# A decoder trunk layer on one core: the first projection unit of the norm stage cut into three ranges of 128 tokens, two weight blocks loaded between token tiles, weight splits moved ahead of masks

### Which function is being tuned?

```python
h = rmsnorm(x, g_pre)                       # x: 1024 prompt rows and 64 sample rows of 1024
s5_x, s5_z, rw_p, rw_z, pl_x, pl_z, gate_cols = jnp.split(h @ w_in, IN_SPLITS, axis=-1)
y_s5, n_re, n_im = s5_mix(s5_x, ...)        # diagonal state space branch
y_rw, n_shift, n_s = rwkv_mix(rw_p, ...)    # RWKV-7 branch
y_pl, n_buf = pool_mix(pl_x, ...)           # causal pooling branch
merged = gates[0] * u_s5 + gates[1] * u_rw + gates[2] * u_pl
return x + rmsnorm(merged @ w_o, g_post), n_re, n_im, n_s, n_shift, n_buf
```

### What does the change do?

The load of the norm's weight row moves ahead of token tile 2, and weight blocks 0 and 1 are loaded behind tiles 2 and 3, with block 2 behind tile 5. ACT writes the high parts of the blocks at tiles 2, 4 and 6 (before: 3, 5 and 6), after the tile's own high part. POOL builds the first half of the level masks, then the low part of block 0, the pair masks, the low part of block 1, the second half of the level masks, the low part of block 2 and then the other masks. TensorE computes the first unit of block 0 as three ranges of 128 tokens, one as soon as its token tile is split, each with all 24 products; so it counts as three pieces of 24 matmuls with 128 columns in place of four pieces of six with 384. The pieces are placed behind earlier tiles.

```diff
@@ phase_start
                 sp.dma_start(e.xt[:, t, :], io["x_prompt"][0, t * P:(t + 1) * P, :]).then_inc(e.x_loaded[t], 16)
-                if t == 2:
+                if t == 1:
                     sp.dma_start(e.gpre_row[:, :], io["norm_pre"].to_broadcast((P, D))).then_inc(e.g_loaded, 16)
-            load_w(sp, io, e, 0)
+                if t in (2, 3):
+                    load_w(sp, io, e, t - 2)
@@ Setup.gpsimd
-        for h0 in (0, C):
+        def level_masks(h0):
...
+        level_masks(0)
         lo(0)
...
         lo(1)
+        level_masks(C)
+        lo(2)
@@ phase_norm, SP
-                    if t < XR + 2:
-                        load_w(sp, io, e, t - XR + 1)
+                    if t == XR:
+                        load_w(sp, io, e, 2)
@@ ACT
-                    if t == 3:
-                        split(0)
                     if t >= 2:
                         hi(t - 2)
-                    if t in (5, 6):
-                        split(t - 4)
+                    if t in (2, 4, 6):
+                        split(t // 2 - 1)
@@ POOL
                 setup.gpsimd(pool, lo)
-                lo(2)
@@ TensorE
+                def first_rows(t):
+
+                    pe.wait_ge(lo_done, 2 * (t + 1))
+                    pe.wait_ge(e.w_lo, 1)
+                    at = slice(t * P, t * P + P)
+                    for k in range(KT):
+                        mm = split_mm(pe, e.proj_ps[0][:, at], e.whi[0][:, k], e.wlo[0][:, k], e.h_hi[:, k, at], e.h_lo[:, k, at], k == 0, k == KT - 1)
+                    if t == 2:
+                        mm.then_inc(e.p_mm, 1)
+
                 def first_unit(piece):
-                    u, part = divmod(piece, PIECES)
+                    if piece < 3:
+                        first_rows(piece)
+                        return
+                    u, part = divmod(piece + 1, PIECES)
...
-UNITS_AFTER = (0, 0, 0, 0, 1, 3, 5, 7, 12)
+UNITS_AFTER = (0, 0, 0, 2, 4, 6, 8, 10, 11)
```

More of the change, by code:

```diff
@@ L168, in gpsimd @@
                 select(v, b - 1, [[2 * b, C // (2 * b)], [0, b]], -1)
-        ch.wait()
+            ch.wait()
+        level_masks(0)
         lo(0)
```

### Where does the old version spend its time?

The page is one execution under the profiler, slowest core; times in us unless marked ns, Lnnn a source line. Parts: engine busy times, 40 slices in busy tenths (PEclk is TensorE's granted clock), DMA queues, the critical chain, the costliest instruction groups (busy, mean ns, idle before and its releaser), DMA issues.

```text
span 1356.6 us, 32202 instructions
## 1 busy us (share of the span) xinstructions
PE 1301.9 (96%) x14024; PEld 1191.4 (88%) x14024; DVE 780.9 (58%) x1518; ACT 440.8 (32%) x783; POOL 398.2 (29%) x406
## 2 busy tenths in 40 slices
PE   5999999999999999999999999999999989899997
PEld 5898999999989989989998989999986689798885
DVE  6496837454536557382746647383634549889222
ACT  7222122232425234252524334252524431123211
POOL 7228648371220313022131313022110043144000
PEclk9999999999999999999999999999997999999999
DMA  8341444334612212131222213131124485465211
GB/s 236 85 132 27 120 131 113 89 100 118 171 49 79 80 55 87 57 99 60 70 74 81 74 45 99 61 86 60 47 102 163 118 263 167 119 191 190 93 70 39
DMA packets 167725, 139.08 MB, mean 103 GB/s; under 512 B 34143, under 2 KB 156688, under 8 KB 167456
## 3 DMA queue, kind: packets, MB, share of 16 engines
q1 hardware_dynamic: 157314, 119.69, 30.0%
q10 hardware_dynamic: 10270, 17.32, 4.2%
HBM read 91.36 MB, written 42.34 MB: 99 GB/s over the span
## 4 chain that ended last, share of the span: by engine, by line
PE 73%; DVE 11%; ACT 6%; issue 3%; DMA 2%; ACTq 1%; POOL 1%; SPq 0%; DVEq 0%
PE f_ps L365 11%; PE f_ps L367 10%; PE f_ps L366 10%; PE q L2322 8%; PE proj_ps L365 4%; PE proj_ps L367 4%; PE proj_ps L366 4%; PE q L367 2%; PE q L366 2%; PE q L365 2%; DVE early L2035 2%; PE q L2335 2%; PE f_ps L2212 2%; ACT L1425 2%; PE q L2372 1%
## 5 line engine op out<-in xcount | busy, mean ns | idle before, releaser
L365 PE MATMUL f_ps<-h_hi,fw_hi 128*128 128x384 f32 (+1 forms) x968 | 332.8, 344 | 7.1 <-DVE early L2031 2.7
L367 PE MATMUL f_ps<-h_hi,fw_lo 128*128 128x384 f32 (+1 forms) x968 | 316.0, 326 | 0.0
L366 PE MATMUL f_ps<-h_lo,fw_hi 128*128 128x384 f32 (+1 forms) x864 | 281.5, 326 | 0.0
L1351 POOL TENSOR_TENSOR fw_lo<-fw,fw_hi 128x1024 fp32r<-128x1024 f32 x46 | 110.0, 2392 | 560.3 <-ACT fw_hi L1410 560.0
L365 PEld LDWEIGHTS f_ps<-h_hi,fw_hi 128*128 128x128 f32 x968 | 181.5, 188 | 20.2 <-issue 5.4
L367 PEld LDWEIGHTS f_ps<-h_hi,fw_lo 128*128 128x128 f32 x968 | 181.8, 188 | 0.0
L366 PEld LDWEIGHTS f_ps<-h_lo,fw_hi 128*128 128x128 f32 x864 | 162.4, 188 | 1.7 <-issue 1.7
L1425 ACT ACTIVATE f_out<-f_ps 128x384 f32<-128x384 f32 (+1 forms) x108 | 51.0, 473 | 276.2 <-PE f_ps L367 272.5
L1840 DVE TENSOR_TENSOR t_m<-t_m,q 128x256 f32<-128x256 f32 (+1 forms) x66 | 27.6, 418 | 165.8 <-PE q L2322 165.8
L365 PE MATMUL proj_ps<-h_hi,fw_hi 128*128 128x384 f32 (+1 forms) x336 | 114.7, 341 | 1.6 <-PEq L231 1.1
L367 PE MATMUL proj_ps<-h_hi,fw_lo 128*128 128x384 f32 (+1 forms) x336 | 111.4, 332 | 0.0
(11 more groups left out here) (450 smaller groups left out, 2872.5 us busy)
## 6 DMA issues: line engine op xcount, KB each, us to landing
fw<-in_w_in_dram SPq DMA_DIRECT2D x50, 512.0 KB, 4.4
projected<-f_out SPq DMA_DIRECT2D x72, 192.0 KB, 2.3
f_out<-projected SPq DMA_DIRECT2D x48, 192.0 KB, 2.7
projected<-proj_out SPq DMA_DIRECT2D x16, 544.5 KB, 4.5
raw<-projected SPq DMA_DIRECT2D x7, 838.5 KB, 6.7
projected<-f_out SPq DMA_DIRECT2D x36, 160.0 KB, 1.8
branch_z<-projected ACTq DMA_DIRECT2D x8, 544.0 KB, 5.9
xt<-in_x_prompt_dram SPq DMA_DIRECT2D x8, 512.0 KB, 5.7
```

Of the source, the lines that this page charges most:

```text
L365: pe.matmul(out, whi, xhi, start=first, stop=False)
L366: pe.matmul(out, whi, xlo, start=False, stop=False)
L367: return pe.matmul(out, wlo, xhi, start=False, stop=last)
L1351: pool.tensor_tensor(wlo[:, g % 2], wst[:, g % 2], whi[:, g % 2].bitcast(F32), ALU.subtract).then_inc(fw_lo, 1)
```

### How fast was the old version?

| | |
|---|---|
| median of 3 runs | 1358.68 us (1355.55 to 1359.3) |
| the profiled execution: time / span | 1358.42 us / 1356.6 us |
| granted TensorE clock, mean of the span | 0.986 |
| TensorE matmul, busy | 1301.9 us (96%) |
| DVE / ACT / POOL, busy | 780.9 / 440.8 / 398.2 us |
| share of the chain that ended last | PE 73%, DVE 11%, ACT 6% |

### What happened to the run time?

The kernel now needs 0.72% more time.

The changed kernel takes 1368.04 us (median of 6 runs, 1365.76 to 1370.15) against 1358.66 us before (6 runs, 1355.55 to 1361.03): ratio 1.0072, 95% interval 1.0053 to 1.0091, so 9.4 us slower. The profiled execution spans 1368.2 us (1369.89 us timed). The page has TensorE busy for 1308.5 us (1301.9 before) in 14072 matmuls (14024 before), and the mean granted clock is 0.978 (0.986 before). The two means don't compare: the profile of the kernel before has 1.00 from 10 to 45 us, although its matmuls of 384 columns start 0.32 us apart until 29 us, as they do in the changed kernel where 0.50 was granted (at 57 us), and 0.17 us apart behind that. So the clock of the kernel before is read from the spacing of its matmuls.

What follows compares the result with a forecast made beforehand. TensorE was taken to bound the kernel, in the norm stage too from 23.3 us on. Terms 1.7 + 1.5 + 1.6 - 1.5 gave 3.3 us sooner at the hand-over, mostly reaching the end: 1355.4 us, range 1351.5 to 1359.5.

Steps and rivals of the forecast that it cites:

- The price of the short matmuls: Block 0's first unit on TensorE: 72 matmuls of 128 columns replace 24 of 384, a loss put at 1.5 us.
- The step that failed in sign: TensorE in the norm stage: work without a gap raises the clock some 3 us sooner, worth about 1.5 us.
- The start of the projection work: Norm stage: first range starts at 19.7 us, not 23.3 us; 3.6 us lead less 1.9 us of overtaken transposes.
- TensorE's wait of 1.62 us for block 2's low part: Norm stage: TensorE's idle time for block 2's low part goes, a gain of 1.6 us.
- The forecast's way to the other side: Norm stage: 48 low-clock short matmuls delay tile 4 by 9 us, DVE and ACT limit; 1363 us, slower 0.09.

### Why was the prediction wrong?

The changed kernel takes 1368.0 us where 1355.4 us were forecast, with a range that ended at 1359.5 us: 9.4 us slower in place of 3.3 us faster. The main cause is that cutting the first unit into ranges of 128 tokens made 72 short matmuls that TensorE starts no closer than 0.213 us apart at the low clock level, and that the clock, which had fallen in a wait ahead of them, stayed low through most of them: the unit took 13.4 us of TensorE's time in place of 6.6 us. With the ranges undone and the rest kept, the kernel took 1358.7 us (ratio to the kernel before 1.002); with the ranges and their places alone it took 1363.8 us (1.0062). The second cause is a start that is 4.85 us later; with the new load order alone the kernel took 1359.3 us (1.0024).

Point by point:

- The price of the short matmuls was the mis-sized term. The forecast put the loss at 1.5 us, between the 4.3 us of 24 long matmuls at the high level and 7.2 us for 72 short ones at 0.1 us. It was 6.8 us: in the changed kernel the first 48 start 0.213 us apart and take 10.3 us, the last 24 take 3.1 us more, where the unit took 6.6 us before. The forecast took the high level's price for all 72, although it let them start at 19.7 us and had the clock rise only some 3 us sooner than before, so at about 26 us. Here a matmul with a new stationary block (the operand that is loaded ahead of it and held) cost about the same with 128 as with 256 columns: cut into 256 and 128 tokens, the 256-column matmuls also started 0.213 us (0.117 us at the high level) apart, and that kernel took 1354.9 us, 0.22% under the kernel before. That the floor is the load of the stationary block is argued from its sizes, and not shown by a run. The Trainium skill ("TensorE: Matmul & The Clock Gate", section LDWEIGHTS) gives the columns of the stationary block over 1.2 GHz for such a load, an estimate of 0.107 us for 128; in the trace such loads start 0.111 us apart at the high level, close to it, and 0.213 us apart, twice that, at the low one; the record of a single load is longer than the estimate at both (0.19 and 0.33 us), and neighbours overlap.
- The step that failed in sign is the clock. The forecast took it that work without a gap raises the clock, here some 3 us sooner, worth 1.5 us. In the changed kernel the clock was already high at tile 2's transposes (1.06 us) and fell in the 3.27 us in which TensorE then waited for tile 3 (its transposes took 1.94 us). TensorE worked without a gap from 24.2 us, with short matmuls from 25.8 us, and still the clock was granted at 0.58 of full speed over 30 to 40 us; it rose near 38 us, against 29 us before. With the old load order in the changed kernel it stayed at 0.50 for all 72 short matmuls. Ten unused matmuls of 384 columns put into that wait ran at the high level themselves, left 1.46 us of wait, and the clock stayed high from there on; the kernel went from 1361.8 to 1355.7 us: that is the number that shows what the low clock cost.
- The start of the projection work was forecast at 19.7 us, 3.6 us earlier than before. It came at 25.8 us, 2.4 us later. Of these 6 us, 4.85 us are the start block: the forecast looked at which load comes first, and not at what SP needs to issue one behind a weight load (3.62 us), while all engines wait for SP at the block's end. In the kernel before with the new load order alone, and the last two of these loads issued behind the block's end, the engines began at 5.07 us and the time was that of the kernel before (ratio 0.9988, 0.9973 to 1.0002). The Trainium skill ("DMA: Bandwidth & Descriptors", section Issuing engines are not separate DMA queues) calls the sequencer's time to start a DMA usually small relative to the DMA itself; the measured 3.62 us is against a median of 5.2 us to landing for such a tile, so it isn't small here. The rest is ACT, which writes block 0's high part ahead of tile 3's square: tile 3's transposes wait 3.27 us, the wait in which the clock fell.
- TensorE's wait of 1.62 us for block 2's low part went, as forecast. The new order of splits and masks alone made the kernel 0.26% faster (0.11 to 0.41%): this part was right, and the two others buried it.
- The forecast's way to the other side was named with nearly the right price (0.2 us each, tile 4 held back by 9 us) but with too little weight (slower had a chance of 0.09), and with another limit: it had DVE and ACT fall behind. Tile 4's transposes began 15.1 us later than before, 10.3 us of it behind 48 short matmuls, and TensorE itself worked without a gap, with DVE busy 3.1 us of 10 between 30 and 40 us.

The sum of what was measured at the hand-over, the start of the projection stage (8.4 us later than before): the first projection matmul 2.4 us later, and the stretch from it to the end of the setup transposes 28.1 us (25.76 to 53.85) in place of 22.1 us (23.34 to 45.44), together 8.4 us. The stretch holds tile 4's transposes now (1.6 us more) and no wait for block 2 (1.6 us less); block 0's first unit takes 6.8 us more, and tile 5's transposes, at the high level now, 0.8 us less. That makes up the 6.0 us.

What stays open: why the single executions of the kernels with three ranges differ in the moment when the clock rises; why an issue of SP behind a weight load is slow in some places and not in others; and how a lead at the hand-over comes to the end. Hand-overs 3.4 to 5.7 us earlier than before (two ranges, with and without unused matmuls) all end in a gain of 2.6 to 2.7 us; two ranges with a shorter start block had one 2.9 us earlier and a gain of 1.3 us, three ranges with ten unused matmuls one 3.0 us earlier and no gain, the new order of splits and masks alone one 0.5 us earlier and a gain of 2.5 us. From the hand-over to the end the profiled executions took between 1302.0 and 1313.2 us (1310.0 us before, 1313.2 us after the change), so a hand-over and a median differ by several us for reasons that no run here separates.

### What carries over to other kernels?

Before cutting a matmul into shorter ones that each bring a stationary block, read from the trace what the shortest spacing is: here 128 columns were hardly cheaper than 256 (0.213 us both at the low level, 0.11 and 0.12 us at the high one); three ranges of 128 tokens lost, where 256 and 128 tokens won. Look at the clock at the start of new work, and don't count on that work to raise it: here short matmuls without a gap left a low clock low for 12 us. A few wide matmuls in a wait were worth more than they cost, because the clock stayed up and the time behind them was TensorE's own. And what SP issued ahead of the end of the start block was paid for by every engine: look at the issue times of the loads, and not only at their order.

### What did the runs show that was not expected?

- An issue on SP took 3.62 us (3.49 us when issued later, 1.45 us behind the first weight load) when it followed a weight load of 128 x 8 pieces of 512 bytes, against 0.44 to 0.50 us for a tile load behind tile loads. Not every issue behind such a load is slow: one in the kernel before, at 11.76 us, took 0.33 us.
- 72 matmuls with 128 columns, with tile 4's transposes among them and no gap, left the clock at the low level for 19 us and more in the changed kernel with the old load order, but a row that began at the high level stayed there: 48 of them at 0.111 us each.
- The clock was already high at tile 2's transposes, 1.06 us, and low again at tile 3's, 1.94 us, behind a wait of 3.27 us; with ranges alone a wait of 1.58 us stood between them, and the clock fell there too.
- Ten matmuls whose result nobody uses, in that wait, made a kernel 6 us faster (1361.8 to 1355.7 us).
